# A hybrid RG-LRU and chunk-MLP layer on 8 cores: held last feature blocks, one more skew of heads, norms by Ln and Exp

**Profile.** How to read it: one execution, slowest core, us unless ns; L and a number is a source line. 1 busy time by engine, 2 the same in 40 slices (tenths; PEclk the granted TensorE clock), 3 DMA queues, 4 the chain that set the end, 5 groups by cost and what they waited for, 6 DMA issues and landing times.

```text
span 2229.6 us, 33122 instructions; the slowest of 8 cores (2221.9 to 2229.6 us)
## 1 busy us (share of the span) xinstructions
PE 2084.6 (93%) x13264; PEld 1218.1 (55%) x13264; DVE 825.9 (37%) x1151; ACT 577.0 (26%) x853; POOL 128.8 (6%) x243
## 2 busy tenths in 40 slices
PE   5766979999999999999999999999999999999994
PEld 5553434444445665655666655656655656665652
DVE  3444889995214485321111221224321111221214
ACT  3337778885111221111000111111111000111100
POOL 0000101100000000000000000000000000000000
PEclk9877979999999999999999999999999999999997
DMA  9998757778428797896555555556895555555553
GB/s 235 242 183 145 125 90 119 119 119 171 85 38 179 167 182 133 144 172 114 108 95 104 105 95 107 101 97 127 183 220 106 101 99 107 97 102 107 95 95 114
DMA packets 50405, 285.73 MB, mean 128 GB/s; under 512 B 5840, under 2 KB 6992, under 8 KB 23888
## 3 DMA queue, kind: packets, MB, share of 16 engines
q0 software_dynamic: 34416, 224.15, 58.5%
q1 hardware_dynamic: 15840, 59.48, 7.9%
HBM read 488.85 MB, written 18.89 MB: 228 GB/s over the span
## 4 chain that ended last, share of the span: by engine, by line
PE 83%; DVE 8%; DMA 5%; issue 2%; ACT 2%; DVEq 0%; ACTq 0%; SPq 0%; POOLq 0%
PE ps L154 83%; DMA w_ada<-w_ada 2%; DMA xso<-x_oth 1%; DMA w_ff<-w_ff 1%; DVE uxc L323 1%; DVE MH L327 1%; DVE oxc L323 1%; DVE xA L323 1%; DVE TI L319 1%; DVE TI L323 1%; ACT L309 0%; DVE MH L316 0%; DVE hT L319 0%; DVE OMH L327 0%; DVE MH L319 0%
## 5 line engine op out<-in xcount | busy, mean ns | idle before, releaser
L154 PE MATMUL ps<-h2T,w_ff 128*128 128x512 bf16 (+1 forms) x4096 | 671.2, 327 | 3.3 <-DMA w_ff<-w_ff 3.0
L154 PE MATMUL ps<-aT,w_ff 128*128 128x512 bf16 (+1 forms) x4096 | 666.3, 326 | 0.0
L154 PEld LDWEIGHTS ps<-h2T,w_ff 128*128 128x128 bf16 x4096 | 400.5, 98 | 271.1 <-issue 8.1
L154 PEld LDWEIGHTS ps<-aT,w_ff 128*128 128x128 bf16 x4096 | 400.1, 98 | 265.5
L309 ACT ACTIVATE aT<-ps 128x512 bf16<-128x512 f32 (+1 forms) x256 | 124.9, 490 | 881.0 <-DVE ps L314 881.0
L323 DVE SCALAR_TENSOR_TENSOR xA<-ps,modT,xA 128x512 f32<-128x512 f32 (+1 forms) x160 | 98.8, 617 | 608.1 <-PE ps L154 608.1
L314 DVE TENSOR_SCALAR ps<-ps 128x512 f32<-128x512 f32 (+1 forms) x256 | 144.4, 566 | 475.6 <-PE ps L154 475.6
L173 POOL DMA_DIRECT2D w_ff<-w_ff x128 | 67.6, 528 | 1252.9 <-PE ps L154 1240.1
L309 ACT ACTIVATE sq<-xA 128x512 f32<-128x512 f32 x90 | 47.1, 523 | 343.0 <-DVE xA L323 336.0
L154 PE MATMUL ps<-sqo,ones 128*128 128x256 f32 (+1 forms) x352 | 85.6, 404 | 26.2 <-ACT sqo L309 18.8
L154 PE MATMUL ps<-hTo,w_x 128*128 128x512 bf16 (+1 forms) x384 | 75.8, 354 | 24.3 <-DVE hTo L316 24.3
(11 more groups left out here) (107 smaller groups left out, 1335.7 us busy)
## 6 DMA issues: line engine op xcount, KB each, us to landing
w_ff<-w_ff POOLq DMA_DIRECT2D x128, 1024.0 KB, 8.9
w_ada<-w_ada POOLq DMA_DIRECT2D x48, 1024.0 KB, 16.6
w_out<-w_out POOLq DMA_DIRECT2D x16, 1024.0 KB, 13.3
xso<-x_own SPq DMA_DIRECT2D x6, 2048.0 KB, 17.7
y_own<-xA SPq DMA_DIRECT2D x32, 384.0 KB, 5.5
xso<-x_oth SPq DMA_DIRECT2D x4, 2048.0 KB, 24.2
w_x<-w_x POOLq DMA_DIRECT2D x16, 512.0 KB, 17.1
xA<-x_res SPq DMA_DIRECT2D x16, 384.0 KB, 19.5
```

The lines of the kernel that those rows point to most:

```text
L154: ins = E.matmul(m[0], lhsT=m[1], rhs=m[2], start=m[3], stop=m[4])
```

**Timings so far.**

- median of 3 runs: 2230.57 us (2229.32 to 2231.06)
- the profiled execution's own time: 2231.48 us
- its span on the slowest core: 2229.6 us (cores: 2221.9 to 2229.6)
- TensorE busy: 2084.6 us (93%)
- VectorE busy: 825.9 us (37%)
- ScalarE busy: 577.0 us (26%), of it 46 table loads, 59.0 us
- feed-forward matmuls, mean of one: 327 and 326 ns
- idle of TensorE ahead of feed-forward matmuls: 3.3 us, 3.0 of it for weights

**Computes.**

```python
h = _rmsnorm(x, p['norm1_g']) * (1.0 + scale1) + shift1
proj = h @ p['w_in']
y_rg, x_rg = proj[..., :D_RG], proj[..., D_RG:2 * D_RG]
uv = jax.nn.gelu(proj[..., 2 * D_RG:])
xc = _centred_dwconv(x_rg, p['conv_w'], p['conv_b'])
# per direction: r, i = sigmoid(block_diag(xc)); log_a = -8 r softplus(-lam)
# h_t = exp(log_a) h_{t-1} + sqrt(1 - a^2) * (i * xc)
rg_out = jax.nn.gelu(y_rg) * (hf + hb)
ch_out = _chunk_sgu(uv[..., :D_CH], uv[..., D_CH:], p['sgu_w'], p['sgu_b'], n_chunks)
x = x + gate1 * (jnp.concatenate([rg_out, ch_out], axis=-1) @ p['w_out'])
h2 = _rmsnorm(x, p['norm2_g']) * (1.0 + scale2) + shift2
x = x + gate2 * (jnp.square(jax.nn.relu(h2 @ p['w_ff1'])) @ p['w_ff2'])
y = _rmsnorm(x, final_g)
# D_MODEL 2048, D_RG = D_CH = 1024, 8 heads of 128, D_FF 8192
```

**Patch.** The loop over the other half's heads runs one head further ahead, with a third set of the tiles that it fills (in the place where one of the two `oxr` buffers was, which moves). In the last half of the feed-forward the last six weight blocks are held at once: all six are multiplied with the first token tile, whose statistic is then taken, then with the second, while outputs of the first are written. For that the ring grows by four units after the chunk MLP. The statistic's inverse root there is exp(-0.5 ln(.)) on ScalarE, tile by tile, in place of a root on ScalarE and a reciprocal on VectorE.

```diff
+    def unit_at(p):
+        return RING + p * UNIT if p < NUNIT else X16 + (p - NUNIT) * UNIT
     def ring_place(n):
         p = head[0]
-        if p + n > NUNIT:
+        if p < NUNIT < p + n:
+            p = NUNIT
+        if p + n > nunit[0]:
             p = 0
         return p
...
-    oxr = [at(r5 + 4096, [128, 1028], F32, "oxr"), at(X16, [128, 1028], F32, "oxr")]
+    oxr = [at(r5 + 4096, [128, 1028], F32, "oxr"), at(CH + 14528, [128, 1028], F32, "oxr")]
...
-    OTA = [at(GY + i * 12288, [128, 1024], F32, "OTA") for i in range(2)]
+    OTA = [at(o_, [128, 1024], F32, "OTA") for o_ in (GY, GY + 12288, X16)]
... (OTI and OMH likewise; s = h % 3 in oth_te, oth_pre, oth_sqrt, oth_scan)
     oth_te(0)
-    own_progress()
     oth_conv(1)
     oth_x(2)
     oth_pre(0)
+    oth_te(1)
+    oth_sqrt(0)
+    own_progress()
+    oth_conv(2)
+    oth_x(3)
     for h in range(8):
-        oth_sqrt(h)
-        if h == 7:
-            own_gates(0, 0)
         oth_scan(h)
-        if h + 1 < 8:
-            oth_te(h + 1)
         if h + 2 < 8:
-            oth_conv(h + 2)
-        if h + 3 < 8:
-            oth_x(h + 3)
+            oth_te(h + 2)
         if h + 1 < 8:
             oth_pre(h + 1)
+            oth_sqrt(h + 1)
+        if h + 3 < 8:
+            oth_conv(h + 3)
+        if h + 4 < 8:
+            oth_x(h + 4)
...
+        if h == 6:
+            own_gates(0, 0)
...
     mod_late()
     nbank[0] = 8
+    nunit[0] = NUNIT + 4
+    ring_issue()
...
-    def stat_end():
+    def stat_tile(o_, n_):
         while todo:
             stat_sum()
+        p = bank()
+        T.mm([(p[:, 0:n_], ones_f[:, :], ss[:, o_:o_ + n_], True, True)])
+        act(rs[:, o_:o_ + n_], p[:, 0:n_], AF.Ln, bias=cst[:, 0:1], scale=1.0 / DM)
+        act(rs[:, o_:o_ + n_], rs[:, o_:o_ + n_], AF.Exp, scale=-0.5)
+
+    def stat_end():
         for o_, n_ in TILES:
-            p = bank()
-            T.mm([(p[:, 0:n_], ones_f[:, :], ss[:, o_:o_ + n_], True, True)])
-            act(rs[:, o_:o_ + n_], p[:, 0:n_], AF.Sqrt, bias=cst[:, 0:1], scale=1.0 / DM)
-        recip(rs[:, :], rs[:, :])
+            stat_tile(o_, n_)
...
-            for f in range(16):
+            last = g == 1 and hf == 1
+            for f in range(10 if last else 16):
                 w, n = acquire("ff2", hf * 16 + f)
-                for ti, (o_, n_) in enumerate(TILES):
... (the block's work is now ff2_tile(f, w, ti), unchanged)
+                for ti in range(2):
+                    ff2_tile(f, w, ti)
                 release(n)
-    stat_end()
-    for f in range(16):
-        y_out(1, f, 0, GRP, "y")
+            if last:
+                held = [acquire("ff2", hf * 16 + f) for f in range(10, 16)]
+                for ti in range(2):
+                    for j in range(6):
+                        ff2_tile(10 + j, held[j][0], ti)
+                        if ti == 1:
+                            release(held[j][1])
+                            for f in range(4 * (j - 1), 4 * j) if 0 < j < 5 else ():
+                                y_out(1, f, *TILES[0], "y")
+                    stat_tile(*TILES[ti])
+                for f in range(16):
+                    y_out(1, f, *TILES[1], "z")
```

More of the change, by code:

```diff
@@ L352, in emit @@
     head = [0]
+    nunit = [NUNIT]
     live = []
     nxt = [0, 0]
+    def unit_at(p):
+        return RING + p * UNIT if p < NUNIT else X16 + (p - NUNIT) * UNIT
     def ring_place(n):
         p = head[0]
-        if p + n > NUNIT:
+        if p < NUNIT < p + n:
+            p = NUNIT
+        if p + n > nunit[0]:
             p = 0
@@ L368, in ring_free @@
             span.update(range(q, q + u))
-        return not any(k in span for k in range(p, p + n)) and used + n <= NUNIT
+        return not any(k in span for k in range(p, p + n)) and used + n <= nunit[0]
     def ring_issue():
@@ L378, in ring_issue @@
             if not ring_free(p, n):
-                free = [q for q in range(0, NUNIT - n + 1) if ring_free(q, n)]
+                free = [q for q in range(0, nunit[0] - n + 1) if not q < NUNIT < q + n and ring_free(q, n)]
                 if not free:
@@ L382, in ring_issue @@
                 p = free[0]
-            tile = at(RING + p * UNIT, [128, shp[0], shp[1]], BF16, "w_" + key[0])
+            tile = at(unit_at(p), [128, shp[0], shp[1]], BF16, "w_" + key[0])
             T.dma("pool", tile[:, :, :].rearrange("p a b -> p (a b)"), ap, f"ring{nxt[0] % 16}")
@@ L396, in acquire @@
             head[0] = p + n
-            return at(RING + p * UNIT, [128, shp[0], shp[1]], BF16, "w_" + kind), len(rec) - 1
+            return at(unit_at(p), [128, shp[0], shp[1]], BF16, "w_" + kind), len(rec) - 1
         n = nxt[1]
@@ L561, in emit @@
     assert r5 + 18464 <= SB_END
-    OTA = [at(GY + i * 12288, [128, 1024], F32, "OTA") for i in range(2)]
-    OTI = [at(GY + i * 12288 + 4096, [128, 1024], F32, "OTI") for i in range(2)]
-    OMH = [at(GY + i * 12288 + 8192, [128, 1024], F32, "OMH") for i in range(2)]
+    OTA = [at(o_, [128, 1024], F32, "OTA") for o_ in (GY, GY + 12288, X16)]
+    OTI = [at(o_ + 4096, [128, 1024], F32, "OTI") for o_ in (GY, GY + 12288, X16)]
+    OMH = [at(o_ + 8192, [128, 1024], F32, "OMH") for o_ in (GY, GY + 12288, X16)]
     def conv(dst, xr, lo, n, wname, h):
@@ L594, in oth_te @@
     def oth_te(h):
-        s = h % 2
+        s = h % 3
         g = 16 + h
@@ L605, in oth_pre @@
     def oth_pre(h):
-        s = h % 2
+        s = h % 3
         ts(OMH[s][:, :], OMH[s][:, :], 1.0, -0.25, ALU.min, ALU.mult)
-        stt(OTI[s][:, :], OTI[s][:, :], 1.0, oxc[s][:, :], ALU.add, ALU.mult)
+        stt(OTI[s][:, :], OTI[s][:, :], 1.0, oxc[h % 2][:, :], ALU.add, ALU.mult)
     def oth_sqrt(h):
-        s = h % 2
+        s = h % 3
         act(OMH[s][:, :], OMH[s][:, :], AF.Sqrt, bias=cst[:, 1:2], scale=1.0)
     def oth_scan(h):
-        s = h % 2
+        s = h % 3
         tt(OTI[s][:, :], OTI[s][:, :], OMH[s][:, :], ALU.mult)
@@ L956, in emit, with ff2_tile @@
                     T.dma("sp", xA[:, f, :], x1s[f], f"xl{f}", ins=[f])
-            for f in range(16):
-                w, n = acquire("ff2", hf * 16 + f)
-                for ti, (o_, n_) in enumerate(TILES):
[L960 to L965, removed]
-                release(n)
-    stat_end()
-    for f in range(16):
-        y_out(1, f, 0, GRP, "y")
+            def ff2_tile(f, w, ti):
+                o_, n_ = TILES[ti]
+                p = bank()
+                T.mm([(p[:, 0:n_], w[:, k, :], aT[:, k, o_:o_ + n_], k == 0, k == 31) for k in range(32)])
+                x_ = xA[:, f, o_:o_ + n_]
+                stt(x_, p[:, 0:n_], ec(modT, 5, f, te(g, ti)), x_, ALU.mult, ALU.add)
+                if hf == 1:
+                    stat_add(x_, f == 0, o_, n_)
+            last = g == 1 and hf == 1
+            for f in range(10 if last else 16):
+                w, n = acquire("ff2", hf * 16 + f)
+                for ti in range(2):
+                    ff2_tile(f, w, ti)
+                release(n)
+            if last:
[10 more added lines that the diff above has]
+                    y_out(1, f, *TILES[1], "z")
     T.finish()
```

**After the run.** Run time went down by 0.69%.

The changed kernel takes 2215.4 us: 0.9931 of the time before (95% interval 0.9911 to 0.9950) times 2230.82 us, 15.4 us less. Times and ratios here are those of undisturbed runs. The profiled execution is one of 2216.3 us.

A forecast was written before the change was run, and what follows sets the result against it. TensorE was taken to idle behind VectorE's convolutions in the other half's heads, and outputs to trail the last matmul at the end. 2230.6 - 11 (heads) - 9 (end) - 1 (ring) = 2209.6, so about 2209 us, range 2199 to 2220.

The forecast's parts named there:

- The end: Behind the last matmul: 8.5 us off the outputs and 5 for the reciprocal, about 2 and 2.5 given back; 9 us won.
- Sixteen outputs of 256 columns: At the kernel's end: sixteen outputs left behind the last matmul, about 0.4 us each, 6.4 us in all.
- the holding: End of the kernel: with the last six blocks held, the 512-column tile is stored under matmuls; 8.5 us off the outputs.
- the reciprocal's replacement: End of the kernel: Ln and Exp in place of the 4.95 us reciprocal, counted as 5 us off.
- The other two terms: Given back at the end: about 2 us for table loads, 2.5 us where TensorE waits for the first tile's statistic.
- The loop over the other half's heads: Stage at about 198 to 312 us: one more skew wins 11 of the 19 us in three TensorE gaps.
- three waits of TensorE: Other half's heads: 4.82 us ahead of one head, 7.90 ahead of the last, 6.34 behind ScalarE; 11 of 19 us won.
- a price: Ahead of the first scan: one more 7.45 us projection, the own scaling and a table load.
- the third wait: After the last head: TensorE's 6.34 us behind ScalarE, to shrink because the last root runs before the own gates.
- The scaling of the own tokens: Other half's heads: ScalarE work said to stand ahead of the first scan, 3.8 us, part of the skew's price.
- The ring: Weight buffering: the larger weight ring was credited with 1 us.
- The rival: Weights and VectorE limit the heads, later first scan costs outright, end stalls eat its gain: about 2236 us; slower 0.03.

**Why the prediction was right, and where its steps were off.**

The time fell by 15.4 us, to 2215.4, where 21 were forecast, to 2209, and 2215.4 lies inside the range. The main cause is what leaves the end of the kernel: the stretch behind the last feed-forward product fell from 30.3 to 17.9 us, with 3.6 us given back in the feed-forward ahead of it. Beside it stand two gains of about 7 us, by the larger weight ring and the loop's new order, and one loss of 5.4 us that was not foreseen.

*The end: 9 us forecast, 12.4 - 3.6 = 8.8 measured.* Right in size; that its parts add up is in part luck. Sixteen outputs of 256 columns took 6.42 us where 6.4 were estimated. With the holding alone undone the end took 25.8 us: so the reciprocal's replacement is worth 4.5 us, where 5 were forecast, and the holding 7.9, where 8.5 were, less the 3.6. The other two terms were off in opposite directions: two table loads, about 2 us, were charged that never came, and TensorE gave back 3.6 us instead of 2.5. The 3.6 are a 2.57 us wait for the statistic and the float32 matmul of that tile, which now stands between feed-forward products; on three of the eight cores the products behind the wait are slower too (192 products in 22.8 us on one core, 21.1 on another). The Trainium skill, "ScalarE: Activation LUTs", on table sets, states that one set holds both Ln and Exp, so that Ln followed by Exp needs one table load. The trace agrees: on the core of the page the last table load is at 771.2 us, and from there to the end squares, Ln, Exp and squares again follow each other with none. (The kernel has 44 loads instead of 46, but that is the loop's doing: with the old loop and the new norms it has 46.)

*The loop over the other half's heads: 11 of 19 us of TensorE's waits forecast, 7.0 measured.* The direction was right and the term too large. The prediction added up three waits of TensorE (4.82, 7.90 and 6.34 us) and left 8 us to VectorE without working it out. It named a price, work that now stands ahead of the first scan, but its sum has no term for it, and that is most of what it missed: from the first head's scan to the last's the loop is 11.2 us shorter (94.7 to 83.5), but the first scan comes 4.0 us later behind the first gate product (14.3 to 18.4). Of the 11.2 us, 3.7 come from three middle heads, ahead of whose scans VectorE no longer waits 1.5 us for a root (12.0 us from scan to scan instead of 13.2), and 8.4 from the last two, whose convolutions were done earlier (7.4 and 6.1 us instead of 13.2 and 8.7); about 1 us is lost at the other two. As the 11 was not derived from such rows, that it agrees with the 11.2 is luck. With the new order TensorE still waits there (3.09, 4.26 and 5.72 us), since VectorE paces the middle of the loop: with the bfloat16 copy of each head written a second time (0.69 us), an iteration took 12.82 us instead of 12.03, and the whole stretch 2.8 us more. The step that failed outright is the third wait: it was said to go because the last head's root runs before the own gates, but that root itself waits 3.47 us for VectorE, and 5.72 of 6.34 us stay. The scaling of the own tokens was named as part of the price, but it runs behind the first root and does not delay the first scan; with the scaling moved into the loop the stretch was 1.9 us shorter, since VectorE's wait of 1.5 us for the second root went.

*The ring: 1 us forecast, 7.6 measured.* The mis-sized term. The page showed 3.0 us of waits for feed-forward weights on one core, and the prediction credited 1 us without working it out. That core has the fewest: on the eight cores they add up to 3.0 to 8.0 us. The first feed-forward stretch of the first group was 181.7 us long in the median of the cores and is 174.1; with the ring's growth put off to the second token group it was 182.1 again, and the kernel took 2226.6 us. Its waits are short and many (0.3 to 3.0 us each, three to six on a core) and cost more than their length where the products behind them are slow for a while (behind a wait of 2.65 us, 64 products took 12.25 us instead of 10.56). The Trainium skill, "Perfetto Trace Analysis", on identifying performance opportunities, states that the same gap repeated on the engine that should be saturated can mean that there is too little SBUF for the next tile. The trace agrees: four more ring units took these gaps away while the DMA engines stayed as busy (share 1.02 and 1.00 in the same 20 us).

*What the sum lacked: 5.4 us lost at the value weights.* The loop's new order asks for its weights in another order. From then on the blocks of one and of two units lie at other places in the ring; at the end of the own heads the two free units were not adjacent, and the first block of value weights (`w_v`) went out 11.1 us ahead of its use instead of 21.6, together with the second. The second then landed 17.3 us behind its request instead of 10.4, and TensorE waits for it, 1.45 to 5.10 us; the products behind a long wait are slow at first. With a single weight block put at another place the stretch of the `w_v` products fell back from 104.6 to 99.2 us and the kernel took 2208.7 to 2210.9 us; with the old loop it was 99.2 us as well. So of the 7.0 us that the loop won, the order of its requests lost 5.4 again, and the loop's new order as built is worth nothing that can be told from the noise: with the old order alone put back the kernel took 2216.1 us, against 2215.4 with the new.

Added up: 12.4 - 3.6 + 7.0 + 7.6 - 5.4 - 0.3 (own heads) = 17.7 us by the medians of the stretches; the median span of the cores fell by 16.7 us and the time, that of the slowest core, by 15.4. Against these the forecast of 21 had a loop 4 us too good, a ring 6.6 us too small and no loss of 5.4: that it came as near as it did is in part luck, since a gain and a loss that it did not see nearly cancel.

*The rival* (weights and VectorE limit the heads, 2236 us) named the right limiter, but not its effect: VectorE keeps a part of the gain and does not turn it into a loss.

**What to carry to other kernels.**

A wait of one engine is won only up to the next engine's work: before counting it, add up the busy time of the engine that ends it over the whole loop, and give the longer run-up of a deeper skew a term of its own in the sum. Changing the order of work also changes the order of weight requests, and in a ring with blocks of two sizes that moves every later block; look at when each block is requested relative to its first use, also hundreds of microseconds behind the change. Short waits for weights that repeat were worth more here than their sum in the profile of one core (7.6 us against 3.0): measure the length of the stretch on all cores.

**What the runs showed of the hardware.**

Behind a wait of a few us TensorE's products can run at the lower clock for a while: in the kernel after, the granted clock was 0.66 in the mean between 535 and 545 us, around a wait of 5.10 us for `w_v`, that is in part 1.2 GHz instead of 2.4, and 184 `w_v` products took 41.84 us there against 39.87 behind a wait of 1.45 us on another core.

Of two `w_v` blocks of 1024 KB requested 0.7 us apart, the second landed 17.3 us behind its request; in the kernel before, where the first had gone 11 us ahead of it, it took 10.4 us.

In the kernel that writes the bfloat16 copy of each head of the other half twice, TensorE's granted clock was 0.81 from 320 to 400 us on core 7, and 1.00 on core 3 (columns: stretch, length, busy time and count of TensorE, its weight loads, VectorE, ScalarE, GpSimd; granted clock; DMA share; GB/s):

```profile
320.00:400.00 80.00, 77.68 (x465) 34.38 (x464) 67.60 (x76) 59.08 (x69) 5.81 (x11) 0.81 0.52 83
```

```profile
320.00:400.00 80.00, 73.43 (x504) 34.93 (x502) 74.69 (x82) 69.82 (x81) 8.66 (x15) 1.00 0.65 105
```

The own heads took 226.5 us on that core instead of 215.8. Ahead of it, from 300 to 310 us, TensorE was half idle on both cores alike (busy 4.95 and 5.91 of 10 us). 0.81 is neither of the engine's two levels of 1.2 and 2.4 GHz (0.5 and 1.0), and it was the same in each 10 us from 310 to 400. Core 6 showed it as well in this execution; the mean over the span that goes with it, 0.96 instead of 0.97, came on other cores in others, and also in executions of the kernel before; whether a stretch at 0.81 stood behind it there is not known. What sets it off, and whether an edit makes it more frequent, was not tried and stays open.
